# Decay and beta rows of the DeltaNet heads fetched by transfers, and q and k normalised one pair ahead, in a one-core hybrid decoder layer

## The chip, the cores and the metric

One core of a Trainium2 chip runs the whole layer in one launch. The metric is the device time of the launch in microseconds, the median of a few runs. Times inside the launch are counted from the start of the profiled span. TensorE multiplies, VectorE, ScalarE and GpSimd (POOL) do the elementwise work, SyncE (SP) issues most transfers.

## What is computed

One decoder layer on 512 tokens of width 2048: a norm, an input projection, eight heads of stick-breaking attention beside eight heads of gated DeltaNet (head width 128), an output projection with a residual, then a mixture of experts. The change lies in the DeltaNet part:

```python
gq = l2_normalize(heads(qkv[..., :GDN_WIDTH], GDN_HEADS))
gk = l2_normalize(heads(qkv[..., GDN_WIDTH:2 * GDN_WIDTH], GDN_HEADS))
beta = jax.nn.sigmoid(gb)
log_decay = -(exp(a_log) * softplus(ga + dt_bias))
...
gc = jnp.cumsum(g, axis=-1)
diff = gc[..., :, None] - gc[..., None, :]
decay = jnp.where(incl, jnp.exp(jnp.where(incl, diff, 0.0)), 0.0)
lmat = jnp.where(strict, jnp.einsum('bhncd,bhnkd->bhnck', k_beta, k) * decay, 0.0)
t_inv = triangular_solve(lmat + eye, eye)
attn_intra = jnp.einsum('bhncd,bhnkd->bhnck', q, k) * decay
```

after which a scan over chunks carries a state, and the output is normalised by its root mean square, weighted and multiplied by silu(z).

## The kernel before, in words

The program is a row of stages: setup (norm and transposes), the first part of the projection, the stick-breaking stage, the Delta stage (599 to 1079 us of the span), the output projection, routing, the experts. Each stage is written out engine by engine; an engine works through its own list in order and waits on semaphores.

**The Delta stage** (`delta_stage`, L745) does the eight heads in four pairs, two heads (u = 0, 1) at a time, with four chunks of 128 tokens (NT = 4). A head's arrays lie as 128 partitions x 512. To keep TensorE at work meanwhile, the rest of the input projection is woven in: `Filler` (L121) cuts it into units of four chunks. A chunk is loaded by SP into a ring of four buffers (L148), rounded by ScalarE into its high part (`split_hi`, L161), subtracted by VectorE into its low part (`split_lo`, L165), and multiplied on TensorE in 24 products of 128x512 (L177 to L179). The high and low parts have two buffers each, so the split of chunk c waits for the products of chunk c-2. ScalarE copies a finished unit out (L186). The first three pairs hold chunks 0 to 7 (`products(i, c)`); the fourth has none.

**Ahead of the pairs** TensorE does chunk 0 of a unit, sums the log decay with two small matmuls (L1265, L1266), and goes on with chunks 1 to 3. VectorE has the first half of the convolution of pair 0 (L1097, L1100), the small gate tables g, beta, gcc (the summed decay), nbe (L1109 to L1132), the level masks lvl (L1136, L1138), the split of chunk 2, the second half of the convolution, then the splits of chunks 3 to 8. The sums of squares of q and k (L1282) come after chunk 3. GpSimd builds the rows of pair 0.

**The rows.** For the decay matrix each head needs the summed decay along the tokens, the same in all 128 partitions, and so it needs beta. GpSimd multiplies the triangle by g and the identity by beta (`rows`, L887 to L891) into row_g and row_b, and TensorE multiplies these by a matrix of ones (L1294, L1301) into PSUM banks 3u and 3u+1. row_g and row_b are also the two buffers of the level masks (blk, L904), so GpSimd builds the next pair's rows after the level products (L1346) have read them.

**One pair** (`heads`): TensorE: decay rows (L1294, once the previous pair's logarithm has read bank 3u), chunk 0, beta rows (L1301), k-k (L1306, wants the normalised k), chunk 1, k-q (L1313), transpose of k (L1318), chunk 2, transposes (L1325, L1331), chunk 3, then six levels that build the inverse (L1346, L1352, L1354) with chunks 4 and 5 among and behind them, the scan over the four token chunks (L1365 to L1387) with chunk 6, then chunk 7 and the sum of squares of the output (L1396). VectorE: diff of row and column (L1155), after the previous pair's stored output has left dt and at (`mix_out`); the normalisation of q and k (L1159, L1162); the split of chunk 1; dt times beta row, times k-k, into at (L1170, L1173); split of chunk 2; and so on to the levels (L1207, L1209), with the next pair's convolution between them, the scan, and at the end the output's norm (L1246) and the product with z (L1251). ScalarE: exponential of diff (L1008) and of the decay row (eg, L1010), then its halves of the splits; in the last steps of the scan it makes the reciprocal roots for the next pair's q and k (L959, L963), at the end the square, logarithm and exponential for the output's norm (L1065, L1070, L1073) and the rounded output (L1077). GpSimd: dt times the triangle (L896), the level masks (L904), q times eg (L911), the next rows (L889), the low part of the output (L923), which SP stores together with the high part (L853).

Of the kernel before, what the change touches and what calls it, by code (L numbers as in the profile page):

```python
# [744 lines left out]
def delta_stage(nc, s, io, mix_hi, mix_lo, mix_in, fill):  # L745
# [5 lines left out]
    with ExitStack() as ctx:  # L751
# [8 lines left out]
        def sem(name):  # L760
# [11 lines left out]
        lvl = one("lvl", [P, LEVELS, P])  # L772
        raw = sb("d_raw", [P, 3, TAPS - 1 + T])
# [20 lines left out]
                 "rows_done", "row_mm", "row2_mm", "eg_done", "diff_done", "dt_done", "dtm_done", "dtb_done", "kk_done",  # L794
# [6 lines left out]
            "gpar_in", "gmset", "gstep", "gmm", "lstep", "zeroed"))  # L801
        block = ctx.enter_context(nc.Block())
# [29 lines left out]
        @block.sync  # L832
        def _(sp):
            def load(i):
                sp.wait_ge(fill.stored, fill.stored_of(TILE_GV + 2 * i))
                for u in range(2):
                    if i:
                        sp.wait_ge(m["conv_done"][u], i * 3 + AHEAD)
                    sp.dma_start(raw[u][:, :, TAPS - 1:], io.proj_gdn[:, :, i * 2 + u:i * 2 + u + 1, :].rearrange(
                        "p g e t -> p (g e) t")).then_inc(m["tiles_in"][u], 16)  # L840

            def load_z(i):
                sp.wait_ge(fill.stored, fill.stored_of(TILE_GZ + 2 * i))
# [12 lines left out]
            load(0)  # L856
            sp.dma_start(alog[:], io.a_log.broadcast_to([P, HEADS])).then_inc(par_in, 16)
            sp.dma_start(dtb[:], io.dt_bias.broadcast_to([P, HEADS])).then_inc(par_in, 16)
            for c in range(8):
                fill.load(sp, io, UNIT * 4 + c + F_RAW)  # L860
                if c == 5:
                    fill.store(sp, io, UNIT)
            fill.store(sp, io, UNIT + 1)
            for i in range(PAIRS):
                unit = UNIT + 2 * (i + 1)
                if i + 1 < PAIRS:
                    load(i + 1)
                    for c in range(6):
                        fill.load(sp, io, unit * 4 + c + F_RAW)
                    fill.store(sp, io, unit)  # L870
                load_z(i)
                if i + 1 < PAIRS:
                    for c in (6, 7):
                        fill.load(sp, io, unit * 4 + c + F_RAW)
                    fill.store(sp, io, unit + 1)
                    store_mix(i)

        @block.gpsimd
        def _(pool):
# [7 lines left out]
            def rows(i, u, n):  # L887
                out, mat, tab = ((row_g[u], s.tri, g), (row_b[u], s.ident, beta))[n]
                pool.tensor_tensor(out=out[:], in0=mat[:].unsqueeze(1).broadcast_to([P, NT, P]),  # L889
                                   in1=tab[:, bass.ds(i * 2 + u, 1), :].rearrange("p h c -> p (h c)").unsqueeze(  # L890
                                       2).broadcast_to([P, NT, P]), op=ALU.mult).then_inc(m["rows_done"][u], 1)  # L891

            def heads(i, more):
# [4 lines left out]
                for l in LV:  # L898
                    for u in range(2):
                        if l == 1:  # L900
                            pool.wait_ge(m["at_done"][u], i + 1)
                        if l > 2:
# [4 lines left out]
                    if l == 2:  # L907
                        for u in range(2):
                            pool.wait_ge(m["kq_done"][u], i + 1)
                            pool.wait_ge(m["eg_done"][u], i + 1)  # L910
# [19 lines left out]
            for u in range(2):  # L930
                for n in range(2):
                    rows(0, u, n)
# [10 lines left out]
        def _(act):  # L943
# [61 lines left out]
            def heads(i, more, ahead):  # L1005
# [3 lines left out]
                for u in range(2):  # L1009
                    nc.scalar.activation(eg[u][:], ps[:, 3 * u, :], ACT.Exp).then_inc(m["eg_done"][u], 1)  # L1010
# [74 lines left out]
        def _(dve):  # L1085
# [19 lines left out]
            for step in CONV[:len(CONV) // 2]:  # L1105
# [27 lines left out]
                                           op1=ALU.mult).then_inc(gstep, 1)  # L1133
            dve.wait_ge(lstep, 2)
# [14 lines left out]
            def heads(i, more, ahead):  # L1149
                for u in range(2):  # L1150
                    head = i * 2 + u
                    dve.wait_ge(m["row_mm"][u], i + 1)
                    dve.wait_ge(m["mix_out"][u], i * 32 + AHEAD)
                    for c in range(NT):
                        nc.vector.tensor_scalar(dt[u][:, c, :], chunks(ps[:, 3 * u, :])[:, c, :], col(gcc, head, c),  # L1155
                                                0.0, ALU.subtract, ALU.min).then_inc(m["diff_done"][u], 1)
                for u in range(2):
# [5 lines left out]
                                            ALU.mult).then_inc(m["qkn_done"][u], 1)  # L1163
                if more:
# [54 lines left out]
                for c in range(NT):  # L1219
# [22 lines left out]
                    if ahead and c == 1:  # L1242
                        split(i, 8)
                for u in range(2):
# [7 lines left out]

            with dve.Fori(0, PAIRS - 2) as i:
# [5 lines left out]
        def _(pe):  # L1259
# [30 lines left out]
            def heads(i, more):  # L1290
                for u in range(2):
# [6 lines left out]
                for u in range(2):  # L1298
# [11 lines left out]
                for u in range(2):  # L1310
                    pe.wait_ge(m["eg_done"][u], i + 1)
# [3 lines left out]
                for u in range(2):  # L1315
                    pe.wait_ge(m["dtb_done"][u], i + 1)
# [928 lines left out]
def build(nc, args, out):  # L2245
# [3 lines left out]
    io.mix_lo = nc.dram_tensor("mix_lo_scratch", (KT, P, T), F32R, kind="Internal").ap()  # L2249
    io.x2 = nc.dram_tensor("x2_scratch", (T, D), F32, kind="Internal").ap()  # L2250
# [24 lines left out]
```

## Time and profile before

| what | us |
|---|---|
| median of three runs | 2315.72 (2315.35 to 2317.46) |
| the profiled execution, its own time | 2320.61 |
| its span | 2319.0 |
| TensorE matmuls busy | 2113.5 (91%) |
| VectorE busy | 747.6 (32%) |
| ScalarE busy | 538.1 (23%) |
| GpSimd busy | 166.3 (7%) |
| granted TensorE clock, mean | 0.947 |

The profile is one execution. Matmuls overlap in the pipeline, so the records of one group are longer than the step from one to the next. A granted clock of 1.00 is 2.4 GHz, 0.50 is 1.2 GHz. The Delta stage takes a fifth of the span. The gap between profiled time and median is larger than the spread of the runs, so differences are to be taken between executions of a kind.

### The profile page before, as it was taken

To read this page: it belongs to the slowest core of one execution; us is meant where nothing else is said; L and a number is where in the kernel's file an instruction comes from. 1 tells how busy PE (TensorE), PEld (TensorE's weight loads), DVE (VectorE), ACT (ScalarE), POOL (GpSimd) and SP (SyncE) were. 2 spreads that over 40 slices of the span, in tenths; PEclk is the share of its full clock that TensorE was granted. 3 is DMA by queue.
4 is the path that set the end of the run, shared out by engine and by line. 5 is a ranking of instruction groups with operands and counts; after the bars stand their busy time and mean duration, and the time that the engine had idled before them with its cause. 6 is when DMAs were issued, how large, how long until landed. Compare 5 with 4: busy or idle time off the path is not lost. (4 is left out here: it accounts for less than half of the span.)

```text
span 2319.0 us, 25730 instructions
## 1 busy us (share of the span) xinstructions
PE 2113.5 (91%) x9822; PEld 1357.8 (59%) x9822; DVE 747.6 (32%) x1152; ACT 538.1 (23%) x938; POOL 166.3 (7%) x167
## 2 busy tenths in 40 slices
PE   5999998999899999976999499999999999999998
PEld 4888886677688787865877334443433444333433
DVE  4122121444546464552222412222222222222223
ACT  4221221444333434333222121011101111111110
POOL 0000000000122222240000000000000000000000
PEclk9999999999898999987999699999999999999999
DMA  5334331333331312053520789999999999999997
GB/s 211 118 109 137 117 127 58 96 112 97 109 118 38 108 45 99 9 163 99 197 99 29 293 360 395 418 411 417 416 416 411 422 420 421 421 421 418 418 416 290
DMA packets 142618, 549.67 MB, mean 237 GB/s; under 512 B 19459, under 2 KB 44134, under 8 KB 92262
## 3 DMA queue, kind: packets, MB, share of 16 engines
q1 hardware_dynamic: 130518, 512.26, 56.6%
q0 software_dynamic: 12048, 36.71, 4.5%
q8 instruction: 34, 0.56, 0.1%
q14 instruction: 18, 0.15, 0.0%
HBM read 526.90 MB, written 30.41 MB: 240 GB/s over the span
## 5 line engine op out<-in xcount | busy, mean ns | idle before, releaser
L2069 PE MATMUL ps<-e_raw,e_xT 128*64 128x512 f32 x2016 | 455.3, 602 | 0.4 <-ACT e_xT L1796 0.4
L2069 PEld LDWEIGHTS ps<-e_raw,e_xT 128*64 128x64 f32 x2016 | 140.8, 139 | 282.6 <-issue 281.5
L1966 DVE TENSOR_TENSOR x<-ps,x 128x2048 f32<-128x2048 f32 x60 | 137.5, 2291 | 226.5 <-PE ps L2127 226.5
L2100 PE MATMUL ps<-e_raw,e_hT 128*64 128x512 f32 x960 | 209.3, 594 | 0.0
L430 PE MATMUL ps<-hT_hi,w_hi 128*128 128x512 f32 x512 | 200.1, 391 | 6.5 <-DVE w_lo L407 6.5
L431 PE MATMUL ps<-hT_lo,w_hi 128*128 128x512 f32 x512 | 199.7, 390 | 0.0
L432 PE MATMUL ps<-hT_hi,w_lo 128*128 128x512 f32 x512 | 199.7, 390 | 0.0
L177 PE MATMUL ps<-hT_hi,f_hi 128*128 128x512 f32 x384 | 158.8, 414 | 4.0 <-PEq L88 2.7
L407 DVE TENSOR_TENSOR w_lo<-w_raw,w_hi 128x2048 fp32r<-128x2048 f32 x32 | 73.2, 2292 | 264.3 <-ACT w_hi L366 264.3
L178 PE MATMUL ps<-hT_lo,f_hi 128*128 128x512 f32 x384 | 153.6, 400 | 0.0
L179 PE MATMUL ps<-hT_hi,f_lo 128*128 128x512 f32 x384 | 153.3, 399 | 0.0
L2100 PEld LDWEIGHTS ps<-e_raw,e_hT 128*64 128x64 f32 x960 | 67.6, 137 | 130.3 <-issue 128.5
L1796 ACT ACTIVATE e_xT<-ps,r_w2e 128x128 f32<-128x128 f32 x256 | 67.9, 412 | 269.7 <-PE ps L2053 269.7
L2007 DVE SCALAR_TENSOR_TENSOR e_y_lo<-ps,e_mid_g,e_y_hi 128x512 fp32r<-128x512 f32 x64 | 43.7, 744 | 243.9 <-ACT e_y_hi L1813 243.9
L366 ACT ACTIVATE w_hi<-w_raw 128x2048 fp32r<-128x2048 f32 x32 | 61.2, 1916 | 262.8 <-PE ps L432 260.9
L1573 PE MATMUL ps<-o_hi,hT_hi 128*128 128x512 f32 x256 | 102.9, 402 | 17.7 <-DVE o_lo L1523 17.7
L2126 PE MATMUL ps<-e_y_hi,e_selT 128*128 128x512 f32 x240 | 115.0, 479 | 0.2 <-DVE e_y_lo L2007 0.2
L430 PEld LDWEIGHTS ps<-hT_hi,w_hi 128*128 128x128 f32 x512 | 96.5, 189 | 26.6 <-DVE w_lo L407 6.6
L432 PEld LDWEIGHTS ps<-hT_hi,w_lo 128*128 128x128 f32 x512 | 96.5, 188 | 20.2
L431 PEld LDWEIGHTS ps<-hT_lo,w_hi 128*128 128x128 f32 x512 | 96.6, 189 | 19.9
L2127 PE MATMUL ps<-e_y_lo,e_selT 128*128 128x512 f32 x240 | 107.9, 450 | 0.0
L1575 PE MATMUL ps<-o_lo,hT_hi 128*128 128x512 f32 x256 | 100.6, 393 | 0.0
(336 smaller groups left out, 2760.2 us busy)
## 6 DMA issues: line engine op xcount, KB each, us to landing
e_raw<-in_w SPq DMA_DIRECT2D x380, 1024.0 KB, 11.3
w_raw<-in_w_in SPq DMA_DIRECT2D x32, 1024.0 KB, 5.2
f_raw<-in_w_in SPq DMA_DIRECT2D x48, 512.0 KB, 3.7
o_raw<-in_w_o SPq DMA_DIRECT2D x16, 1024.0 KB, 5.1
proj_scratch<-p_stage POOLq DMA_DIRECT2D x8, 1024.0 KB, 8.8
s_qkv<-proj_scratch SPq DMA_DIRECT2D x8, 768.0 KB, 5.1
proj_scratch<-f_stage SPq DMA_DIRECT2D x12, 512.0 KB, 4.2
d_raw<-proj_scratch SPq DMA_DIRECT2D x8, 768.0 KB, 5.9
```

The lines of the kernel that those rows point to most:

```text
L177: nc.tensor.matmul(out, self.hi[:, c % 2, k, w], self.hT_hi[:, kt, :], start=kt == 0, stop=False)
L178: nc.tensor.matmul(out, self.hi[:, c % 2, k, w], self.hT_lo[:, kt, :], start=False, stop=False)
L179: mm = nc.tensor.matmul(out, self.lo[:, c % 2, k, w], self.hT_hi[:, kt, :], start=False, stop=kt == KT - 1)
L430: nc.tensor.matmul(out, hi[:, ch % 2, k, w], hT_hi[:, kt, :], start=kt == 0, stop=False)
L431: nc.tensor.matmul(out, hi[:, ch % 2, k, w], hT_lo[:, kt, :], start=False, stop=False)
L432: mm = nc.tensor.matmul(out, lo[:, ch % 2, k, w], hT_hi[:, kt, :], start=False, stop=kt == KT - 1)
L1573: nc.tensor.matmul(out, mix_hi[:, kt, tok], hi[:, j % 2, k], start=kt == 0, stop=False)
L1966: nc.vector.tensor_tensor(x2[:, t, :], ps[:, YB:YB + 4, :].rearrange("p c n -> p (c n)"), x2[:, t, :], ALU.add).then_inc(added, 1)
L2069: mm = nc.tensor.matmul(ps[HALF[u], bank, :], xT[:, k, HALF[u]], w[:, u, j * FE:(j + 1) * FE], start=k == 0, stop=k == KT - 1)
L2100: mm = nc.tensor.matmul(ps[HALF[u], YB + c, :], hT[:, k, HALF[u]], w[:, u, c * FE:(c + 1) * FE], start=k == 0, stop=k == KC - 1)
L2126: nc.tensor.matmul(out, selT[:, t * P:(t + 1) * P], y_hi[:, part], start=True, stop=False)
L2127: mm = nc.tensor.matmul(out, selT[:, t * P:(t + 1) * P], y_lo[:, part], start=False, stop=True)
```

## The change

The rows are no longer built by GpSimd and spread by TensorE. Once, ahead of the pairs, TensorE transposes gcc and beta into 32 partitions x 128 each, VectorE copies them to SBUF (tab_T), SP stores them to a scratch in memory, and then for each pair SP loads each row of 512 values broadcast to all 128 partitions, straight into row_g and row_b. Readers of the rows (diff, the beta product, the exponential eg) take them from SBUF where they took them from PSUM. GpSimd's first level mask, which overwrites row_g, waits for eg. The transposes stand behind chunk 1 on TensorE, the copy ahead of the level masks on VectorE.

The normalisation of q and k leaves the start of the pair on VectorE and stands ahead of the output's norm of the pair before; for the first pair it stands ahead of all pairs. The waits for the logarithm and the output's norm of the pair before move on TensorE to k-q and to the transpose of k.

```diff
             for c in range(8):
                 fill.load(sp, io, UNIT * 4 + c + F_RAW)
+                if c == 3:
+                    sp.wait_ge(tabt_done, 1)
+                    sp.dma_start(io.rows.rearrange("n h (c t) -> (h c) n t", c=NT), tab_T[:]).then_inc(tab_stored, 16)
                 if c == 5:
                     fill.store(sp, io, UNIT)
+                    sp.wait_ge(tab_stored, 16)
+                    load_rows(0)
...
+            def load_rows(i):
+                for n, rows in enumerate((row_g, row_b)):
+                    for u in range(2):
+                        if i:
+                            sp.wait_ge(m["P_mm"][u], i * NLV - 1 + n)
+                        sp.dma_start(row(rows[u]), io.rows[n, i * 2 + u:i * 2 + u + 1, :].broadcast_to([P, T])).then_inc(
+                            m["rows_in"][u], 16)
...
                 load_z(i)
                 if i + 1 < PAIRS:
+                    load_rows(i + 1)
                     for c in (6, 7):
                         fill.load(sp, io, unit * 4 + c + F_RAW)
...
                         if l == 1:
                             pool.wait_ge(m["at_done"][u], i + 1)
+                            pool.wait_ge(m["eg_done"][u], i + 1)
...
-                if more:
-                    for u in range(2):
-                        for n in range(2):
-                            pool.wait_ge(m["P_mm"][u], i * NLV + (NLV - 1 + n))
-                            rows(i + 1, u, n)
...
-                    nc.scalar.activation(eg[u][:], ps[:, 3 * u, :], ACT.Exp).then_inc(m["eg_done"][u], 1)
+                    nc.scalar.activation(eg[u][:], row(row_g[u]), ACT.Exp).then_inc(m["eg_done"][u], 1)
...
+            dve.wait_ge(tabt_mm, 1)
+            nc.vector.tensor_copy(tab_T[:], ps[0:HEADS * NT, 2, 0:2 * P].rearrange("r (n t) -> r n t", n=2)).then_inc(tabt_done, 1)
             dve.wait_ge(lstep, 2)
...
-                    dve.wait_ge(m["row_mm"][u], i + 1)
+                    dve.wait_ge(m["rows_in"][u], i * 32 + 32)
                     dve.wait_ge(m["mix_out"][u], i * 32 + AHEAD)
                     for c in range(NT):
-                        nc.vector.tensor_scalar(dt[u][:, c, :], chunks(ps[:, 3 * u, :])[:, c, :], col(gcc, head, c),
+                        nc.vector.tensor_scalar(dt[u][:, c, :], row_g[u][:, c, :], col(gcc, head, c),
                                                 0.0, ALU.subtract, ALU.min).then_inc(m["diff_done"][u], 1)
...
-                    dve.wait_ge(m["row2_mm"][u], i + 1)
-                    nc.vector.tensor_tensor(at[u][:], dt[u][:], chunks(ps[:, b + 1, :]), ALU.mult).then_inc(m["dtb_done"][u], 1)
+                    nc.vector.tensor_tensor(at[u][:], dt[u][:], row_b[u][:], ALU.mult).then_inc(m["dtb_done"][u], 1)
...
+                if more:
+                    for u in range(2):
+                        dve.wait_ge(m["o_done"][u], i * NT + NT)
+                    normalise(i + 1)
                 for u in range(2):
                     dve.wait_ge(m["or_done"][u], i + 1)
...
-            for c in (1, 2, 3):
+            fill.products(nc, pe, ps, UNIT, 1)
+            pe.wait_ge(mset, 7)
+            pe.wait_ge(gstep, 8)
+            nc.tensor.transpose(ps[0:HEADS * NT, 2, 0:P], gcc[:].rearrange("p h c -> p (h c)"), s.ident[:])
+            nc.tensor.transpose(ps[0:HEADS * NT, 2, P:2 * P], beta[:].rearrange("p h c -> p (h c)"), s.ident[:]).then_inc(tabt_mm, 1)
+            for c in (2, 3):
                 fill.products(nc, pe, ps, UNIT, c)
-            pe.wait_ge(gstep, 8)
+            pe.wait_ge(tabt_done, 1)
...
-                for u in range(2):
-                    pe.wait_ge(m["oln_done"][u], i + AHEAD)
-                    pe.wait_ge(m["rows_done"][u], i * 2 + 1)
-                    nc.tensor.matmul(ps[:, 3 * u, :], s.ones[:], row(row_g[u]), start=True,
-                                     stop=True).then_inc(m["row_mm"][u], 1)
                 if more:
                     products(i, 0)
-                for u in range(2):
-                    pe.wait_ge(m["on_done"][u], i + AHEAD)
-                    pe.wait_ge(m["rows_done"][u], i * 2 + 2)
-                    nc.tensor.matmul(ps[:, 3 * u + 1, :], s.ones[:], row(row_b[u]), start=True,
-                                     stop=True).then_inc(m["row2_mm"][u], 1)
```

## Rows read from the trace of the kernel before

**Rows 1.** Waits of TensorE, 660 to 1080 us: total us, times, longest.

```profile
PE ps L1306 <- DVE d_kn L1162: 15.5, 4, 9.0
...
PE ps L1346 <- DVE d_Y L1209: 5.0, 5, 1.5
```

**Rows 2.** Timeline of TensorE ahead of the pairs (start us, us, what).

```profile
623.49 0.39 PE L177 MATMUL ps<-hT_hi,f_hi 128*128 128x512 f32 x1
...
630.51 0.51 PE L177 MATMUL ps<-hT_hi,f_hi 128*128 128x512 f32 x1 [1.29 <-DVE f_lo L165]
```

**Rows 3.** Timeline of VectorE ahead of the pairs.

```profile
604.68 1.28 DVE L1097 TENSOR_SCALAR d_cv<-d_raw,taps 128x512 f32<-128x512 f32 x3 [1.64 <-DMA d_raw<-proj_scratch]
...
611.84 0.20 DVE L1109 TENSOR_TENSOR gt<-gates,dtb 128x32 f32<-128x32 f32 x1
...
616.08 1.03 DVE L1136 TENSOR_SCALAR d_X<-d_X 128x128 int32<-128x128 int32 x7
...
617.80 1.23 DVE L165 TENSOR_TENSOR f_lo<-f_raw,f_hi 128x1024 fp32r<-128x1024 f32 x1
...
629.25 1.21 DVE L165 TENSOR_TENSOR f_lo<-f_raw,f_hi 128x1024 fp32r<-128x1024 f32 x1
```

**Rows 4.** Timeline of GpSimd: first row product, and one after the levels.

```profile
617.93 2.00 POOL L889 TENSOR_TENSOR d_row_g<-tri,g 128x512 f32<-128x512 f32 x1 [17.90 <-DVE lvl L1138]
...
735.58 1.24 POOL L889 TENSOR_TENSOR d_row_b<-ident,beta 128x512 f32<-128x512 f32 x1 [4.59 <-PE ps L1346]
```

**Rows 5.** Timeline of TensorE in the first pair: beta rows, then k-k.

```profile
669.24 1.88 PE L1301 MATMUL ps<-d_row_b,ones 128*128 128x512 f32 x4
670.95 1.95 PE L1306 MATMUL ps<-d_kn 128*128 128x128 f32 x16
```

**Rows 6.** One line's instructions, L1162: ns least/median/most, first and last start.

```profile
L1162 DVE TENSOR_TENSOR d_kn<-d_cv,d_sq x8: 676/1212/1778, 666.9 to 1008.1; 128x512 f32<-128x512 f32 x8
```

**Rows 7.** Timeline of the boundary to the second pair, several engines.

```profile
772.53 0.75 DVE L1246 SCALAR_TENSOR_TENSOR d_dt<-ps,wn,d_at 128x512 f32<-128x512 f32 x1 [9.71 <-ACT d_at L1073]
...
779.67 1.88 PE L1301 MATMUL ps<-d_row_b,ones 128*128 128x512 f32 x4
...
781.00 1.13 DVE L1155 TENSOR_SCALAR d_dt<-ps,gcc 128x128 f32<-128x128 f32 x4 [0.53 <-DMA mix_lo_scratch<-d_at]
...
782.70 1.06 ACT L1010 ACTIVATE d_eg<-ps 128x512 f32<-128x512 f32 x2
...
785.83 1.21 DVE L165 TENSOR_TENSOR f_lo<-f_raw,f_hi 128x1024 fp32r<-128x1024 f32 x1
...
793.85 1.95 PE L1313 MATMUL ps<-d_qn,d_kn 128*128 128x128 f32 x16
```

**Rows 8.** Windows of TensorE: stretch, its length, busy (instructions), granted clock, transfers.

```profile
784.75:788.20 3.45, 3.45 (x17) 0.52 0.38 125
717.42:730.40 12.98, 12.98 (x61) 0.50 0.14 40
...
1006.60:1010.40 3.80, 3.60 (x16) 0.53 1.27 405
```

**Rows 9.** Timeline of the third pair's start, VectorE and TensorE.

```profile
897.12 1.21 DVE L165 TENSOR_TENSOR f_lo<-f_raw,f_hi 128x1024 fp32r<-128x1024 f32 x1
...
905.42 1.95 PE L1313 MATMUL ps<-d_qn,d_kn 128*128 128x128 f32 x16
```

**Rows 10.** Timeline of the fourth pair's start, GpSimd and VectorE.

```profile
1004.21 3.46 POOL L896 TENSOR_TENSOR d_dt<-d_dt,tri 128x512 f32<-128x512 f32 x2
...
1010.13 0.68 DVE L1170 TENSOR_TENSOR d_at<-d_dt,ps 128x512 f32<-128x512 f32 x1
1010.29 2.66 POOL L904 TENSOR_TENSOR d_row_g<-d_at,lvl 128x512 f32<-128x512 f32 x2 [2.62 <-DVE d_at L1173]
...
1010.91 0.69 DVE L1173 TENSOR_TENSOR d_at<-d_at,ps 128x512 f32<-128x512 f32 x1
```

**Rows 11.** The page's transfer issues: KB each, median us to landing.

```profile
d_raw<-proj_scratch SPq DMA_DIRECT2D x8, 768.0 KB, 5.9
```

More of the change, by code:

```diff
@@ L772, in delta_stage @@
         lvl = one("lvl", [P, LEVELS, P])
+        tab_T = one("d_tab_T", [HEADS * NT, 2, P])
         raw = sb("d_raw", [P, 3, TAPS - 1 + T])
@@ L793, in delta_stage @@
         names = ("tiles_in", "conv1", "conv_done", "silu_done", "sq_done", "ss_done", "dln_done", "dr_done", "qkn_done",
-                 "rows_done", "row_mm", "row2_mm", "eg_done", "diff_done", "dt_done", "dtm_done", "dtb_done", "kk_done",
+                 "rows_in", "eg_done", "diff_done", "dt_done", "dtm_done", "dtb_done", "kk_done",
                  "kq_done", "at_done", "qk_done", "L_done", "X0", "Y0a", "Y0", "blk_done", "qg_done", "kt_done",
@@ L801, in delta_stage @@
             "gpar_in", "gmset", "gstep", "gmm", "lstep", "zeroed"))
+        tabt_mm, tabt_done, tab_stored = sem1("d_tabt_mm"), sem1("d_tabt_done"), sem1("d_tab_stored")
         block = ctx.enter_context(nc.Block())
@@ L885, in _ @@
             pool.wait_ge(lstep, 3)
[L887 to L891, printed above, removed]
             def heads(i, more):
@@ L928, in load_mix @@
                         "e p t -> p e t")).then_inc(mix_in, 16)
-            for u in range(2):
-                for n in range(2):
-                    rows(0, u, n)
             with pool.Fori(0, PAIRS - 1) as i:
@@ L1147, in split, with normalise @@
                 fill.split_lo(nc, dve, i * 2 + (UNIT + 2 + c // 4), c)
-            def heads(i, more, ahead):
-                for u in range(2):
-                    head = i * 2 + u
-                    dve.wait_ge(m["row_mm"][u], i + 1)
-                    dve.wait_ge(m["mix_out"][u], i * 32 + AHEAD)
-                    for c in range(NT):
-                        nc.vector.tensor_scalar(dt[u][:, c, :], chunks(ps[:, 3 * u, :])[:, c, :], col(gcc, head, c),
-                                                0.0, ALU.subtract, ALU.min).then_inc(m["diff_done"][u], 1)
+            def normalise(i):
                 for u in range(2):
@@ L1163, in heads @@
                                             ALU.mult).then_inc(m["qkn_done"][u], 1)
+            def heads(i, more, ahead):
+                for u in range(2):
+                    head = i * 2 + u
+                    dve.wait_ge(m["rows_in"][u], i * 32 + 32)
+                    dve.wait_ge(m["mix_out"][u], i * 32 + AHEAD)
+                    for c in range(NT):
+                        nc.vector.tensor_scalar(dt[u][:, c, :], row_g[u][:, c, :], col(gcc, head, c),
+                                                0.0, ALU.subtract, ALU.min).then_inc(m["diff_done"][u], 1)
                 if more:
@@ L1243, in heads @@
                         split(i, 8)
+                if more:
+                    for u in range(2):
+                        dve.wait_ge(m["o_done"][u], i * NT + NT)
+                    normalise(i + 1)
                 for u in range(2):
@@ L1251, in heads @@
                     nc.vector.tensor_tensor(row(at[u]), row(dt[u]), z[u][:], ALU.mult).then_inc(m["fin_done"][u], 1)
+            normalise(0)
             with dve.Fori(0, PAIRS - 2) as i:
@@ L1290, in heads @@
             def heads(i, more):
-                for u in range(2):
-                    pe.wait_ge(m["oln_done"][u], i + AHEAD)
-                    pe.wait_ge(m["rows_done"][u], i * 2 + 1)
-                    nc.tensor.matmul(ps[:, 3 * u, :], s.ones[:], row(row_g[u]), start=True,
-                                     stop=True).then_inc(m["row_mm"][u], 1)
                 if more:
                     products(i, 0)
-                for u in range(2):
-                    pe.wait_ge(m["on_done"][u], i + AHEAD)
-                    pe.wait_ge(m["rows_done"][u], i * 2 + 2)
-                    nc.tensor.matmul(ps[:, 3 * u + 1, :], s.ones[:], row(row_b[u]), start=True,
-                                     stop=True).then_inc(m["row2_mm"][u], 1)
                 for u in range(2):
@@ L1310, in heads @@
                 for u in range(2):
-                    pe.wait_ge(m["eg_done"][u], i + 1)
+                    pe.wait_ge(m["oln_done"][u], i + AHEAD)
                     for c in range(NT):
@@ L1315, in heads @@
                 for u in range(2):
-                    pe.wait_ge(m["dtb_done"][u], i + 1)
+                    pe.wait_ge(m["on_done"][u], i + AHEAD)
                     for c in range(NT):
@@ L2249, in build @@
     io.mix_lo = nc.dram_tensor("mix_lo_scratch", (KT, P, T), F32R, kind="Internal").ap()
+    io.rows = nc.dram_tensor("rows_scratch", (2, HEADS, T), F32, kind="Internal").ap()
     io.x2 = nc.dram_tensor("x2_scratch", (T, D), F32, kind="Internal").ap()
```

1 line of the change is left out of this document (removed).

## The prediction

> **What bounds the kernel now.** I read the page first, then who waits for whom on TensorE between 660 and 1080 us, then the timelines of that stage. TensorE is by far the busiest engine (the table above), so what can be had are its gaps. The longest in the Delta stage are waits for the normalised k, 15.5 us in four waits, 9.0 us of it in one; then 5.0 us in five waits inside the inverse levels [rows 1]. So the boundary between head pairs is what the change aims at. What counts there is not how much VectorE or GpSimd work goes, but when TensorE gets its next 24 products (a chunk; five and a half us, from 623.49 to 1.29 us before 630.51 [rows 2]).
>
> **The change, part by part.** The sum is made against the profiled execution, 2320.61 us (span 2319.0); that is 4.9 above the median of the three timed runs, 2315.72, and I carry the difference over to the median.
>
> *Prologue: +5.2.* TensorE now transposes gcc and beta after chunk 1 of the unit, and VectorE waits for that, in order, with the level masks, the split of chunk 2 and the second half of the convolution queued behind. Today VectorE goes on at 616.08, splits chunk 2 at 617.80 and ends the convolution at 629.25, where the split of chunk 3 follows; TensorE idles 1.29 us for it and starts chunk 3 at 630.51 [rows 2, 3]. With the change VectorE stands still until chunk 1 ends, about 623.5 (the next chunk starts at 623.49 [rows 2]). The two transposes and the way to VectorE I put at 0.5 and the copy at 0.3 (an estimate: a small VectorE step there, such as L1109, takes 0.20 [rows 3], and the copy is larger): masks from 624.3, split of chunk 2 at 624.3 + (617.80 - 616.08) = 626.1, convolution from 627.3. GpSimd's row products (the first takes 2.00 us [rows 4]) are gone, and they ran beside the second half of the convolution, which took 10.2 us (619.03 to 629.25) where the first half, alone, took 7.2 (604.68 to 611.84) [rows 3]. So it ends at 627.3 + 7.2 = 634.5, the split at 635.7, and chunk 3 starts at 635.75 for 630.51: +5.2. Chunk 2 starts at 627.4 after 3.4 us of idle and, with the half clock priced below, ends by 634.7, so it isn't the later one. Bounds: +4.9 if copy and transposes cost nothing, +8.3 if the convolution still takes 10.2. I take 5.2 because nothing is left on GpSimd there. All behind it is queued on TensorE and moves along.
>
> *First pair: -3.4.* The four ones-matmuls per pair (one for the decay row and one for the beta row of each head) go. Two of them occupy 669.24 to 670.95, 1.71 us [rows 5]; TensorE has no gap in this pair until the levels, so 2 x 1.71 = 3.4 comes out. The diffs, the exponentials and the split behind them are ready by the end of the first chunk and the k-k products. Bounds: -3.4 to 0.
>
> *Second and third pair: -1.6.* The normalisation (four instructions, 0.68 us for one alone [rows 6]) moves into VectorE's wait ahead of the output's norm and costs nothing there: that wait is 9.7 us long [rows 7], and 4 x 0.68 = 2.7 fits. If that cover went, the output's norm would start later by as much. TensorE now does the first chunk and the k-k products without a gap: it reached the beta rows at 779.67 [rows 7], less 1.7 for the decay rows is 778.0, plus 1.7 for k-k (670.95 to the end of its 16, 1.95 with the last one's tail [rows 5]) is 779.7. Then it wants chunk 1, whose split is late next. That split hangs on a chain the change leaves alone: the stores of the previous pair's output must land (781.00 for the second head), then diff, exponential, the eg exponentials (782.70), ScalarE's half of the split, VectorE's half, which ran at 785.83 behind the normalisation [rows 7]. Only this last step comes free. The eg exponentials end at 783.76 and ScalarE's half behind them takes 1; for reading eg's source in SBUF and not in PSUM I allow 0.2. So hi ends at about 784.9, lo runs from 785.0 to 786.2, chunk 1 at 786.25. At full clock it would end at 791.8. But TensorE has idled 6.5 us instead of 3.2 (781.55 to 784.75), and after the present gap it ran 3.4 us at a granted clock of 0.52, about the lower level of 1.2 GHz [rows 8], which the k-k products absorbed; now chunk 1 absorbs it, 1.7 us lost. End 793.5; the next products start today at 793.85 [rows 7]: -0.3. In the third pair the same chain has the split at 897.12 and the next products at 905.42 [rows 9]; the split can run at 895.6, chunk 1 at 896.85, end 904.1: -1.3. Bounds: no fall of the clock, -2.0 and -3.0; as long a fall as the longest in the trace, 13 us at 0.50 [rows 8], 6.5 us lost each, +4.5 and +3.5. I take the 3.4 us since it comes from the same place.
>
> *Fourth pair: -2.3.* No chunks here, so TensorE idles through the whole chain. k-k, k-q and the transpose of k now run early, but the inverse waits for VectorE: mask of dt on GpSimd, then the two products into at, ended at 1011.60 [rows 10]. GpSimd starts the masks at 1004.21, after its own transfer issues, and took 3.46 for both beside the normalisation; two such products a little later took 2.66 [rows 10], which puts the masks at 1005.5 and 1006.9. The first head's two products run from 1005.6 to 1008.0 (1.75 + 0.69), the second's to 1009.3 (0.68 + 0.69): -2.3. Then four SBUF operations of VectorE run beside GpSimd's level masks as now. *Here a rule speaks against the change.* The beta product had one operand in PSUM and took 0.68 though GpSimd started at 1010.29 beside it [rows 10]; now both lie in SBUF, and the k product, which is such a form, took up to 1778 ns for 676 at best [rows 6], hence the 1.75 for the first head. The Trainium skill, SBUF — State Buffer, section Who interferes with whom, says that a VectorE instruction with two SBUF inputs is blocked by a GpSimd one that reads SBUF until it ends; by that the first head waits for the second mask (to 1006.9) and ends 0.3 later than I have it, and the sum would be -2.3. Bounds of this part: -1.0 if the second head's product is held too, -3.1 if neither is.
>
> *Levels: -0.5.* Of the 5.0 us waited for Y, three waits are 1.5 long and stay, since GpSimd's level masks stay; the two short ones fall where the row products ran beside the convolution, 0.5 in all [rows 1, 4]. Bounds 0 to -0.5.
>
> *Transfers: 0.* A pair needs four broadcasts of 256 KB; three times that size lands in 5.9 us [rows 11]. The queue may issue them when the level products are done, about 735.6 (the wait that GpSimd had for the same event [rows 4]), and they are wanted at 781. The loads of chunks 2 and 3 queued behind them are wanted after 780. In the prologue they go out after the split of chunk 5, about 645, wanted after 665. If this cover were gone each pair would wait up to 5.9. GpSimd's first level mask waits for eg now, done well before at.
>
> Sum: 5.2 - 3.4 - 1.6 - 2.3 - 0.5 = **-2.6 us**: 2318.0 for the profiled execution, **2313.1** for the median. The bounds that I hold likely together give -6.5 to +2.5.
>
> **The rivals.** *Faster, the clock.* In the levels of the first pair TensorE ran 13 us at 0.50 after a gap of 1.5 us; at the two other places shown it was 3.4 and 3.8 us [rows 1, 8]. If moving the stage by a few us makes this place like the others, some 9.4 us at half speed come back, 4.7: -7.3, 2308.4. For it: it is the odd one, and the profiled run is 4.9 above the median. Against: nothing in the change touches what leads into that gap, and another pair may draw the long one.
>
> *Slower, the clock at the boundary.* The second and third pair now idle over 6 us ahead of chunk 1. If the lower clock then lasts as in that long case, the term of -1.6 becomes +7.9, and the sum is +6.9: 2322.6. It decides from 3.6 us more lost at each of the two than I have (2 x 3.6 - 2.6 = +4.6). For: the longer idle; against: the idle of 9 us ahead of 1006.60 was followed by 3.8 us at 0.53 [rows 1, 8].
>
> *Boundaries gain in full.* If the chain were not what holds chunk 1, the second and third pair would each give their gap and the row matmuls, 3.2 + 3.4: 11.6 more than I have, 2301.5. Against it stands the wait at 781.00 for the store [rows 7].
>
> *The change doesn't do what it says:* the rows land late and a pair start waits for them; up to 4 x 5.9 less the gains, 2337 at the worst.
>
> **How the numbers follow.** Forecast 0.68, the faster clock 0.19, the slower clock 0.08, full gain 0.03, late rows 0.02. About 0.2% (4.6 us: below 2311.1 or above 2320.3) is what a measurement of this kernel can tell from no change. Of the forecast, 0.06 lies below 2311.1 and 0.01 above 2320.3. Faster 0.19 + 0.03 + 0.06 = 0.28, slower 0.08 + 0.02 + 0.01 = 0.11, the same 0.61. The range takes in the faster clock and the prologue's upper bound: 2307.5 to 2319.0.
>
> **What would show it.** Right: VectorE idle some 8 us up to about 624 with the copy of the table behind it; chunk 3 some 5 us later; no gap ahead of the k-k products; in the second and third pair a gap of 6 to 7 us ahead of chunk 1 instead, with the granted clock low behind it; the fourth pair's first level product 2 to 3 us nearer to the boundary. Wrong: chunk 3 of the prologue within 3 us of where it was, a diff that waits for the row transfer, or products behind the boundary that start over 2 us earlier in the second pair.

## The result, and the profile after

The changed kernel takes 2319.71 us (median of 20 runs, 2314.78 to 2323.40), the kernel before 2315.68 (20 runs, 2311.97 to 2318.58); the ratio is 1.0013, with a 95% interval of 1.0007 to 1.0019. In a second set, of 12 runs, the changed kernel took 2316.98 against 2315.70, a ratio of 1.0009 (1.0001 to 1.0018). I had forecast 2313.1 in a range of 2307.5 to 2319.0. So it is slower by about 0.1%, where I had it faster by as much: still inside the 0.2% that I had called no change, but the sign is wrong and the time lies outside the range.

The profiled execution of the changed kernel took 2317.31 us with a span of 2315.5, so this profile is 3.3 us *below* that of the kernel before, while the medians go the other way. Whoever compares only the two spans learns the wrong sign. The stage has to be taken apart.

The waits of TensorE, 660 to 1080 us, of the changed kernel (total, times, longest):

```profile
PE ps L177 <- DVE f_lo L165: 14.8, 2, 7.4
PE ps L1330 <- DVE d_at L1178: 10.5, 2, 10.2
PE ps L1351 <- DVE d_Y L1214: 7.3, 5, 1.5
...
PE ps L177 <- ACT f_stage L186: 1.2, 1, 1.2
```

The wait for the normalised k [rows 1] is gone. In its place stand two of 7.4 us for the split of chunk 1, and one of 10.2 us in the fourth pair for the decayed matrix at. The waits have moved, not gone.

Ahead of the pairs, TensorE and VectorE, timeline:

```profile
621.00 0.27 PE L1281 MATMUL ps<-ident,gcc 128*32 128x128 f32 x1
...
624.75 0.80 PE L177 MATMUL ps<-hT_hi,f_hi 128*128 128x512 f32 x1 [3.37 <-DVE f_lo L165]
...
633.16 0.39 PE L177 MATMUL ps<-hT_hi,f_hi 128*128 128x512 f32 x1
```

```profile
621.43 0.41 DVE L1137 COPY d_tab_T<-ps 32x256 f32<-32x256 f32 x1 [6.55 <-PE ps L1282]
621.77 1.01 DVE L1140 TENSOR_SCALAR d_X<-d_X 128x128 int32<-128x128 int32 x7
...
623.48 1.22 DVE L165 TENSOR_TENSOR f_lo<-f_raw,f_hi 128x1024 fp32r<-128x1024 f32 x1
624.62 1.27 DVE L1099 TENSOR_SCALAR d_cv<-d_raw,taps 128x512 f32<-128x512 f32 x3
...
631.77 1.22 DVE L165 TENSOR_TENSOR f_lo<-f_raw,f_hi 128x1024 fp32r<-128x1024 f32 x1
```

VectorE stands still for 6.55 us until the transposes behind chunk 1, then does masks, split, convolution, in the order of [rows 3]. From the transposes at 621.00 to the start of chunk 3 at 633.16 are 12.2 us, where the same way took 630.51 - 623.49 = 7.0 [rows 2].

The start of the first pair on TensorE, where the row matmuls stood [rows 5]:

```profile
665.81 0.49 PE L177 MATMUL ps<-hT_hi,f_hi 128*128 128x512 f32 x1 [1.18 <-ACT f_stage L186]
```

The first chunk waits for ScalarE to copy the previous unit out of its banks. The row matmuls had covered that.

The boundary to the second pair, TensorE:

```profile
766.12 1.88 PE L1401 MATMUL ps<-d_dt,ones 128*128 128x512 f32 x4
...
773.43 1.95 PE L1311 MATMUL ps<-d_kn 128*128 128x128 f32 x16
...
782.81 0.80 PE L177 MATMUL ps<-hT_hi,f_hi 128*128 128x512 f32 x1 [7.44 <-DVE f_lo L165]
...
790.76 1.95 PE L1318 MATMUL ps<-d_qn,d_kn 128*128 128x128 f32 x16
```

and VectorE and GpSimd there:

```profile
775.46 0.88 DVE L1168 TENSOR_SCALAR d_dt<-d_row_g,gcc 128x128 f32<-128x128 f32 x4 [3.65 <-DMA mix_lo_scratch<-d_at]
776.98 1.88 DVE L1168 TENSOR_SCALAR d_dt<-d_row_g,gcc 128x128 f32<-128x128 f32 x4 [0.64 <-DMA mix_lo_scratch<-d_at]
781.53 1.22 DVE L165 TENSOR_TENSOR f_lo<-f_raw,f_hi 128x1024 fp32r<-128x1024 f32 x1 [2.68 <-ACT f_hi L161]
```

```profile
777.08 1.30 POOL L906 TENSOR_TENSOR d_dt<-d_dt,tri 128x512 f32<-128x512 f32 x1 [2.61 <-ACT d_dt L1010]
```

The k-k products start without a gap, as they should. Then TensorE waits 7.44 us. The first head's diffs take 0.88 from SBUF (1.13 from PSUM [rows 7]), the second head's 1.88, since GpSimd's mask starts 0.1 us behind them and runs beside them for its whole 1.30. And the clock: windows of TensorE, behind this gap, behind the same gap of the third pair, and in the levels of the third pair:

```profile
782.81:787.80 4.99, 4.99 (x12) 0.50 0.36 105
894.60:900.44 5.84, 5.84 (x14) 0.50 0.39 104
942.03:955.00 12.97, 12.97 (x61) 0.50 0.00 1
```

Chunk 1 runs its first 5.0 us at 0.50, in the third pair 5.8, and the long stretch at half clock, which stood in the first pair's levels [rows 8], is there again, in the third pair.

The fourth pair, VectorE beside GpSimd's second mask, then TensorE's first level product:

```profile
1007.26 1.74 DVE L1175 TENSOR_TENSOR d_at<-d_dt,d_row_b 128x512 f32<-128x512 f32 x1 [2.55 <-POOL d_dt L906]
...
1010.50 0.69 DVE L1178 TENSOR_TENSOR d_at<-d_at,ps 128x512 f32<-128x512 f32 x1
```

```profile
1020.18 3.54 PE L1351 MATMUL ps<-d_X,d_row_g 128*128 128x128 f32 x16 [6.11 <-DVE d_X L1202]
```

**The stage piece by piece.** Each number is the difference of two starts on TensorE in the timelines, in us; in brackets how much of it was at half clock, worked out from the granted clock of that window and good to about half a us. The second profile of the changed kernel is from the experiments, which also gave the last two columns.

| stretch | before | changed | changed again | only the normalisation | only the rows |
|---|---|---|---|---|---|
| last product of chunk 1 to first of chunk 3 | 7.3 | 12.4 | 12.3 | 7.4 | 12.3 |
| end of the unit to k-q, first pair | 16.6 | 14.6 | 14.6 | 16.6 | 14.6 |
| sum of squares to k-q, second pair | 23.8 (3.3) | 24.6 (10.4) | 25.1 (10.0) | 22.9 (3.2) | 23.6 (6.6) |
| the same, third pair | 24.1 (3.4) | 24.9 (10.5) | 23.6 (6.6) | 21.4 (0) | 24.5 (10.3) |
| sum of squares to first level product, fourth pair | 29.9 | 26.8 | 26.8 | 25.7 | 27.9 |
| levels, first pair | 49.9 (14.0) | 45.4 (0) | 45.4 (0) | 45.4 (0) | 50.0 (14.0) |
| levels, second pair | 45.7 (3.7) | 45.4 (0) | 45.4 (3.6) | 45.4 (0) | 45.5 (3.6) |
| levels, third pair | 45.8 (3.7) | 50.0 (14.0) | 48.6 (10.7) | 45.4 (0) | 45.6 (3.6) |
| levels, fourth pair | 34.6 (5.7) | 33.5 (3.1) | 33.3 (2.8) | 34.0 (4.4) | 34.1 (4.5) |
| scan, fourth pair | 15.6 (6.8) | 14.7 (3.4) | 14.7 (3.4) | 14.9 (3.4) | 14.9 (3.4) |

"Levels" runs from the first level product to the first product of the scan. The half clock in brackets for the boundaries counts the idle time too. Between the two profiles of the changed kernel the first, second and fifth row repeat within 0.1. The two boundaries differ by up to 1.3 with the length of the low clock, and the levels of the first three pairs follow the clock more than the order of the instructions.

### The profile page after: what moved, and what is told of

It reads as the page before. It is cut to its first block and busy times, and to the rows that moved or that the text cites. A ratio compares the mean times of both kernels' runs of the same rounds, so it can differ in the third digit from the quotient of the medians.

```text
span 2315.5 us, 25639 instructions
## 1 busy us (share of the span) xinstructions
PE 2096.3 (91%) x9792; PEld 1349.3 (58%) x9792; DVE 731.7 (32%) x1153; ACT 538.1 (23%) x938; POOL 145.6 (6%) x151
```

## The experiments

**1. Copy later.** VectorE's copy of the table behind the split of chunk 3; all else as changed.

```diff
-            dve.wait_ge(tabt_mm, 1)
-            nc.vector.tensor_copy(tab_T[:], ps[0:HEADS * NT, 2, 0:2 * P]...).then_inc(tabt_done, 1)
...
             for c in range(3, 9):
                 fill.split_lo(nc, dve, UNIT + c // 4, c)
+                if c == 3:
+                    dve.wait_ge(tabt_mm, 1)
+                    nc.vector.tensor_copy(tab_T[:], ps[0:HEADS * NT, 2, 0:2 * P]...).then_inc(tabt_done, 1)
```

> The changed kernel, but VectorE copies the transposed table after the split of chunk 3 instead of ahead of the level masks. Theory A (the loss is VectorE standing still for 6.6 us behind chunk 1 ahead of the pairs): TensorE's wait of 3.4 us ahead of chunk 2 is gone, chunk 3 starts some 5 us sooner after chunk 1 than in the changed kernel, and the time is 5 us below it, about 2314.7, 1 us below the kernel before. Rival B (the clock of TensorE in the boundaries and levels makes the loss, and the prologue is given back): within 1.5 us of the changed kernel, 2318 to 2321.

Measured: 2307.57 us, 0.9967 of the kernel before (0.9954 to 0.9980). The wait ahead of chunk 2 is gone and the stretch from chunk 1 to chunk 3 takes 6.0 us. VectorE:

```profile
615.77 1.23 DVE L165 TENSOR_TENSOR f_lo<-f_raw,f_hi 128x1024 fp32r<-128x1024 f32 x1
...
625.20 0.41 DVE L1149 COPY d_tab_T<-ps 32x256 f32<-32x256 f32 x1
```

Theory A holds and is too small. The stretch gives 6.3, of which 1.2 is the freed convolution (6.05 + 1.28 us for its twelve steps here too). The median fell by 12.1, or by 9.4 against the second set of the changed kernel, which ran together with this experiment. In this profile no level stretch had the long fall of the clock (45.4 to 45.6 in the first three pairs), which is worth 4.5; the two make 10.8 and cover the difference. The other runs look the same: the mean granted clock of all five executions is 0.947 to 0.949, where those of the changed kernel lie at 0.939 to 0.948, with a mean of 0.944. Whether the copy's place or something else keeps the long fall away, one profile doesn't show.

**2. Only the normalisation ahead.** The kernel before with:

```diff
+            def normalise(i):
...
+                if more:
+                    for u in range(2):
+                        dve.wait_ge(m["o_done"][u], i * NT + NT)
+                    normalise(i + 1)
                 for u in range(2):
                     dve.wait_ge(m["or_done"][u], i + 1)
```

> The kernel before, with the normalisation of q and k ahead of the output's norm and nothing else. Theory A: no waits for the normalised k are left; in the second and third pair TensorE waits about 5 us ahead of chunk 1 instead of 3.2 ahead of k-k, and the k-q products start within 1 us of where they did (counted from the sum of squares of the output); in the fourth pair the first level product comes 2 to 3 us sooner. Time 1 to 3 us below the kernel before. Rival B (the longer idle costs more through the clock than it gives): k-q starts over 1 us later in both pairs and the time is at or above the kernel before.

Measured: 2307.02 us, 0.9959 (0.9946 to 0.9971), more than expected. TensorE in the second pair:

```profile
777.86 1.95 PE L1313 MATMUL ps<-d_kn 128*128 128x128 f32 x16
...
782.35 0.80 PE L177 MATMUL ps<-hT_hi,f_hi 128*128 128x512 f32 x1 [2.54 <-DVE f_lo L165]
...
789.43 1.95 PE L1320 MATMUL ps<-d_qn,d_kn 128*128 128x128 f32 x16
```

The gap ahead of chunk 1 is 2.5 us and not 7.4: k-k ends 4.1 us later behind the row matmuls, and chunk 1 comes 0.8 us sooner. The half clock is short or absent, and k-q comes 0.9 and 2.7 us sooner than in the kernel before. In the fourth pair 4.2 us are won. No stretch got longer, and this half of the change is a gain alone.

**3. Only the rows.** The changed kernel with `normalise(i)` back behind the diffs.

```diff
                                                 0.0, ALU.subtract, ALU.min).then_inc(m["diff_done"][u], 1)
+                normalise(i)
...
-                if more:
-                    for u in range(2):
-                        dve.wait_ge(m["o_done"][u], i * NT + NT)
-                    normalise(i + 1)
...
-            normalise(0)
```

> The changed kernel with the normalisation back where it was, behind the diffs at the start of each pair. Theory A: prologue +5.0, first pair -2 or less gain, second and third pair about as before (TensorE idles 6 to 7 us ahead of k-k), fourth pair as before: 2 to 4 us above the kernel before. Rival B (the rows from memory alone are a gain and the normalisation is the part that costs): at or below the kernel before.

Measured: 2314.62 us over 11 runs (2308.83 to 2321.89), 0.9995 (0.9985 to 1.0004): the same as before, below the 2 to 4 us more that I had expected. TensorE in the second pair:

```profile
787.65 3.79 PE L1307 MATMUL ps<-d_kn 128*128 128x128 f32 x16 [6.64 <-DVE d_kn L1159]
```

The pieces stand as expected (prologue +5.0, first pair -2.0, the gap ahead of k-k 6.64 us), but the fourth pair gives 2.0 and the runs are spread over 13 us. The time lies where rival B had it; its mechanism, that the normalisation is the part that costs, fails by experiment 2.

**4. The changed kernel again.**

> The changed kernel unchanged, for a second profile and more times. Theory A: chunk 1 to chunk 3 in the prologue, the gap of 7.4 us ahead of chunk 1 in the second and third pair and the start of the fourth repeat within 0.3 us, while the long stretch at half clock in the levels falls in another pair or in none; time 2319.7 within 1.5. Rival B: the levels of each pair repeat too, so the clock's part belongs to the change.

Measured: 2316.98 us over 12 runs, 2.7 below the first set where I had allowed 1.5. The prologue, the first pair, the gap (7.43 us) and the fourth pair repeat within 0.1; the levels stay at 45.4 in the first two pairs and the third again has a long fall, 10.7 us where it was 14.0. Of theory A the last part fails: the fall didn't move between pairs. Two profiles don't prove that it belongs to the change, but they speak for it.

**5. TensorE kept at work in the gap.**

```diff
-            def heads(i, more):
+            def heads(i, more, warm=False):
...
                     mm.then_inc(m["kk_done"][u], 1)
+                if warm:
+                    pe.wait_ge(m["oln_done"][0], i + AHEAD)
+                    for _ in range(8):
+                        nc.tensor.matmul(ps[:, 0, :], s.ones[:], qn[0][:], start=True, stop=True)
                 if more:
                     products(i, 1)
...
-            with pe.Fori(0, PAIRS - 1) as i:
-                heads(i, True)
+            heads(0, True)
+            with pe.Fori(1, PAIRS - 1) as i:
+                heads(i, True, True)
```

> The changed kernel with eight more ones-matmuls (128x512, results not used) on TensorE between k-k and chunk 1 in the second and third pair, where it otherwise waits 7.4 us. Theory A (the gap is set by the split of chunk 1, and what the boundary lost is the lower clock behind the gap): the granted clock stays at 1.00 through chunk 1, from the output's sum of squares to k-q takes 22 to 22.5 us instead of 24.6 to 25.1 in both pairs, and the time is 4 to 5 us below the changed kernel. Rival B (something else makes the boundary as long, e.g. late operands of k-q): still 24.5 or more at a clock of 1.00.

Measured: 2309.09 us, 0.9972 (0.9960 to 0.9985). TensorE, and its clock over the boundary (window, length, busy, clock):

```profile
776.18 7.03 PE L1316 MATMUL ps<-d_qn,ones 128*128 128x512 f32 x16
...
789.65 1.95 PE L1322 MATMUL ps<-d_qn,d_kn 128*128 128x128 f32 x16
```

```profile
775.00:790.00 15.00, 14.24 (x57) 1.00 0.67 223
```

Work whose results nobody reads makes the boundary shorter: 22.6 and 22.3 us instead of 24.6 and 24.9, at a clock of 1.00 throughout. So the split of chunk 1 sets when TensorE goes on, and 2.1 to 2.6 us behind it were the clock. The median fell by 10.6, or 7.9 against the second set, where the two boundaries give 4.7. There is no long fall in the levels here either (45.3 to 45.4), and with its 4.5 us the pieces come to 9.2.

**6. GpSimd's mask behind both diffs.**

```diff
+                pool.wait_ge(m["diff_done"][1], i * NT + NT)
                 for u in range(2):
                     pool.wait_ge(m["dt_done"][u], i + 1)
```

> The changed kernel, with GpSimd's mask of dt waiting for the diffs of both heads. Theory A (the second head's diffs take 1.88 us because GpSimd's mask of the first head holds the SBUF port): they take 0.9, ScalarE's half of the split of chunk 1 and the chunk itself come 0.9 us sooner in the second and third pair. Rival B (the diffs from SBUF are slow by themselves): still 1.7 or more. The time differs from the changed kernel by 1 to 3 us at most.

Measured: 2312.72 us over 11 runs, 0.9986 (0.9977 to 0.9995). The second head's diffs:

```profile
777.79 0.88 DVE L1169 TENSOR_SCALAR d_dt<-d_row_g,gcc 128x128 f32<-128x128 f32 x4 [0.65 <-DMA mix_lo_scratch<-d_at]
```

The 1.88 us become 0.88, and the waits ahead of chunk 1 fall to 6.4 and 6.3 us: it was GpSimd. The Trainium skill, SBUF — State Buffer, section Who interferes with whom, lists `tensor_scalar` among the operations that can take the port pair shared with GpSimd, when their operands meet the conditions for it. By that rule the trace agrees, 0.88 alone and 1.88 beside a mask of 1.30. I had applied the rule to the beta product and not to the diff. The median is 4 to 7 us below the changed kernel, over the 3 us expected at most. The profiled executions, both with the long fall in the third pair's levels, differ by 2.3 us only (2314.97 against 2317.31), and the two boundaries give 2.8 (46.8 for 49.6). So the effect is as expected; what the median fell beyond it has no stretch of its own in this profile and stays open.

**7. The split of chunk 1 first.** On experiment 1, ahead of exponentials and diffs:

```diff
             def heads(i, more, ahead):
+                if more:
+                    split(i, 1)
                 for u in range(2):
                     act.wait_ge(m["diff_done"][u], i * NT + NT)
...
                 if more:
-                    split(i, 1)
                     split(i, 2)
...
             def heads(i, more, ahead):
+                if more:
+                    split(i, 1)
                 for u in range(2):
                     head = i * 2 + u
                     dve.wait_ge(m["rows_in"][u], i * 32 + 32)
...
-                if more:
-                    split(i, 1)
                 for u in range(2):
                     b = 3 * u
```

> The kernel with the copy moved back (first experiment), and the split of chunk 1 put ahead of the exponentials on ScalarE and of the diffs on VectorE in each pair. Theory A (the boundary hangs on the stores of the output, through diff, exponentials and the split queued behind them): chunk 1 follows k-k without a wait in the second and third pair; TensorE then waits 2 to 4 us ahead of chunk 2; k-q 6 to 8 us sooner, the first level product 4 to 6 us sooner in each, and the time is 7 to 12 us below the first experiment, 2296 to 2301. Rival B (the chain only reappears in full ahead of chunk 2): within 3 us of the first experiment.

Measured: 2295.86 us, 0.9913 (0.9900 to 0.9927). TensorE in the second pair:

```profile
761.05 1.88 PE L1403 MATMUL ps<-d_dt,ones 128*128 128x512 f32 x4
...
770.54 0.50 PE L177 MATMUL ps<-hT_hi,f_hi 128*128 128x512 f32 x1 [0.23 <-DVE f_lo L165]
776.23 1.95 PE L1320 MATMUL ps<-d_qn,d_kn 128*128 128x128 f32 x16
...
779.64 0.50 PE L177 MATMUL ps<-hT_hi,f_hi 128*128 128x512 f32 x1 [0.60 <-DVE f_lo L165]
```

The gap is gone, and theory A holds. From the sum of squares to k-q takes 15.2 us instead of the 24.3 and 24.7 of experiment 1, more than the 6 to 8 that I had expected. Some 2.6 of it come back as waits ahead of chunks 2 and 3, so both pairs together give some 13. The stores of the previous output, which I had taken for what holds the boundary, hold only the diffs; the chunk was held by its place in two queues.

**8. Chunk 2 first too**, by the same two moves for `split(i, 2)`.

> As the one before, with the split of chunk 2 ahead of exponentials and diffs too. Theory A: chunk 2 no longer waits either, the wait moves to the transpose of the decayed matrix behind chunk 2, and the first level product of the second and third pair comes 0 to 2 us sooner than there: the same time to 3 us less. Rival B: the first pair pays for it, since its exponentials now wait for chunk 0: 1 to 3 us more.

Measured: 2296.78 us, 0.9922 (0.9909 to 0.9936), the same as experiment 7. The second and third pair gain 0.8 and 0.6, and the first loses 1.6 between k-q and the levels: both theories hold, and cancel.

**9. Without transfers.** Experiment 2 with the split of chunk 1 first.

> The kernel before (rows built by GpSimd and spread by TensorE) with the normalisation ahead and the split of chunk 1 put first, no row transfers at all. Theory A (the two orderings bring the gain of the boundary, the transfers only the row products' time where TensorE has no gap): 3 to 8 us above the same with transfers (2295.86), 2299 to 2304. Rival B (the transfers are what makes the boundary short): above 2304.

Measured: 2298.55 us, 0.9930 (0.9913 to 0.9947), 2.7 above experiment 7, just short of the 3 to 8 of theory A and far from rival B. So once the order is right, fetching the rows by transfers is worth some 3 us, less than the spread of either.

**10. The split first, alone**, on the kernel before.

> The kernel before with the split of chunk 1 put first and nothing else. Theory A: k-k still waits for the normalisation behind the diffs, so chunk 1 can't come sooner than some 15 us behind the sum of squares; only the split behind k-k is saved: 0 to 4 us below the kernel before. Rival B (the split was all that mattered): 8 us or more below.

Measured: 2317.59 us over 11 runs, 1.0007 (0.9998 to 1.0016). Not even the little that theory A gave. TensorE in the second pair:

```profile
781.91 3.78 PE L1307 MATMUL ps<-d_kn 128*128 128x128 f32 x16 [3.25 <-DVE d_kn L1165]
...
792.19 1.95 PE L1314 MATMUL ps<-d_qn,d_kn 128*128 128x128 f32 x16
```

k-k waits for the normalisation as before and chunk 1 right behind it, as expected; the boundary still takes 25.0, where it was 23.8 and 24.1. The low clock makes the difference: it lasted 6.0 us behind each of the two gaps here, and 3.4 in the kernel before. So the split first is worth nothing without the normalisation ahead. The normalisation ahead is worth 8.7 us alone (experiment 2) and 16.7 with the split first (experiment 9).

**11. All of it.** Experiment 7, the mask behind both diffs, and k-k ahead of chunk 0.

```diff
             def heads(i, more):
-                if more:
-                    products(i, 0)
                 for u in range(2):
                     pe.wait_ge(m["qkn_done"][u], i * 2 + 2)
...
                 if more:
+                    products(i, 0)
                     products(i, 1)
```

> Row transfers with the copy moved back, normalisation ahead, split of chunk 1 first, GpSimd's mask behind both diffs, and k-k ahead of chunk 0. Theory A: the first pair no longer waits 1.2 us for ScalarE's copy of the unit, the others gain up to 1 us each from the diffs: 1 to 3 us below 2295.86. Rival B: TensorE waits for the split of chunk 2 instead and the time is within 1 us of 2295.86.

Measured: 2294.21 us (2292.12 to 2298.96), 0.9909 (0.9893 to 0.9925): 21 us below the kernel before. The first pair takes 13.2 for 14.6 up to k-q, so its wait for ScalarE's copy is covered. The median lies 1.7 below experiment 7, less than either's runs are spread, and this profile had a long fall in the second pair's levels (49.9).

## Why the prediction was wrong

*Prologue, +5.2:* right. 12.4 for 7.3 us is +5.1, and moving the copy takes it back. Chunk 1 ahead of it took 1.2 and 0.4 us less in the two profiles of the changed kernel (6.9 and 7.8 for 8.1), because the low clock ended sooner; that is in no term.

*First pair, -3.4:* mis-sized, -2.0. I had TensorE without a gap there; 1.2 us of the row matmuls had covered ScalarE's copy of the unit. I didn't ask what the removed work hid.

*Second and third pair, -1.6:* this step failed. They measured +0.8 and +0.9 in one profile, +1.3 and -0.5 in the other. The gap did move ahead of chunk 1, with the clock low behind it, but both its sizes were wrong. Chunk 1 came 16.7 and 16.6 us after the sum of squares, where the forecast has 16.2 and 15.5. One us of that is the diffs from SBUF, held by GpSimd's mask: without it the times are 15.7 and 15.6 (experiment 6). And the low clock lasted 5.0 and 5.8 us, 5.9 and 2.9 in the second profile, not 3.4. Experiments 2 and 5 show that the row matmuls were no pure cost here: they shortened the gap.

*Fourth pair, -2.3:* mis-sized, -3.1. The held beta product took 1.74 us, as put, and the matrix `at` is ready 2.1 us sooner after the sum of squares. The other 1.0 lies behind it on VectorE: the product with k-q no longer waits for k-q, and the first two products into Y took 2.69 us for 3.33. The levels and the scan behind them took another 2.2 us less in both profiles (1.2 to 1.3 and 1.0), with 6 us less at half clock; for that the sum has no term.

*Levels, -0.5:* nothing where the clock holds. The stretch takes 45.4 with GpSimd's row products (experiment 2) and without. Where the clock falls for some 3.5 us, it takes 45.7 to 45.8 with them (the kernel before, experiment 10) and 45.3 to 45.6 without.

*Transfers, 0:* right, no diff waits for a row.

*The clock in the levels, no term:* as far as the runs show, this step failed too, and it set the sign. The sum was made from one execution and carried over to the median, as if the low clock in the levels took the same time in both kernels' typical runs. As a rival this fall stood with a gain only.

The terms as measured make +5.1 - 2.0 + 1.2 - 3.1 = +1.2 (the second and third pair as the mean of two profiles), and with the rest of the fourth pair -1.0. The medians say +4.0 in one set and +1.3 in the other. I take what is left for long falls of the clock in the levels, 4.5 us each (49.9 against 45.4). Three things speak for it. The profiled execution of the kernel before had such a fall and took 2320.61, more than any of its 20 timed runs. Both profiles of the changed kernel had one too, and took 2317.31 and 2316.80, less than its medians. And the 20 runs of the changed kernel lie in two bunches, nine up to 2318.4 and eleven from 2319.6, their medians 4.5 apart; the mean granted clock of the upper bunch is 0.9425, of the lower 0.9449, which over 2316 us is 11 us more at half clock, about one long fall more. So a typical run of the changed kernel seems to have one or two long falls, and one of the kernel before fewer. The clock of the timed runs shows that the time goes with it; that it fell in the levels, and that the change brings it about, is argued and not shown, since a timed run has no timeline. It can go either way, and my range had left no room above for it. What decides where the fall comes stays open.

## What to carry to other kernels

When a wait goes, look at what is next in the queues of *all* engines that the waiting one needs: here a split that depended on nothing stood behind an exponential that depended on a store, and moving it gave 12 us where the change gave none (experiment 7 against 1). Work of TensorE that seems superfluous may cover another engine's copy or keep the clock up; take it out last. Put a wait for a one-time table behind the work that others are waiting for, not ahead of it. And compare stretches between the same instructions, not spans, when a clock that falls at changing places is worth more than the change.

## What the runs showed of the hardware

Gaps of 7.3 to 7.4 us on TensorE were followed by 2.9 to 5.9 us at half clock (the changed kernel's two profiles and experiment 1), gaps of 3.2 us by 3.4 us (the kernel before) and 6.0 (experiment 10), gaps of 2.5 and 2.4 us by 3.1 us and none (experiment 2), and one of 0.2 us by none (experiment 7). So the same gap was followed by different lengths. A gap of 1.5 us in the levels was followed by nothing, or by about 3.6, 10.7 or 14 us at half clock, in kernels whose TensorE instructions there are the same. The long ones cost 3.2 to 4.5 us, the short ones at most 0.4: a second wait of 1.4 us for VectorE stands in the levels where the clock holds, and behind a fall it is gone or down to 0.2.

A VectorE `tensor_scalar` of 128x128 in SBUF, four in 0.88 us, took 1.88 beside a GpSimd product. The same from PSUM took 1.13 beside one, in the kernel before (VectorE's diff at 781.00 [rows 7]):

```profile
781.21 1.26 POOL L896 TENSOR_TENSOR d_dt<-d_dt,tri 128x512 f32<-128x512 f32 x1 [2.82 <-ACT d_dt L1008]
```
